# Projections and merge gates of a hybrid mixer computed with tokens on partitions, then transposed

### Which function is being tuned?

```python
def hybrid_mixer(h, w_in, ..., w_proj_a, w_proj_b, w_out):
    proj = h @ w_in                       # 1024 -> 512 + 768 + 24 + 1536 + 2048 columns
    q_a, kv_a, gate_a, qkv_b, merge = jnp.split(proj, IN_SPLITS, axis=-1)
    ...
    kc = compress(k_cmp, cmp_pos_k, cmp_w1_k, cmp_w2_k)
    vc = compress(v_cmp, cmp_pos_v, cmp_w1_v, cmp_w2_v)
    o_a = g_a[..., 0:1] * o_cmp + g_a[..., 1:2] * o_sel + g_a[..., 2:3] * o_win
    y_a = o_a.transpose(0, 3, 1, 2, 4).reshape(B, S, NSA_Q_DIM) @ w_proj_a
    ...
    o_b = stick_breaking(qkv_b[0], qkv_b[1], qkv_b[2])
    y_b = o_b.transpose(0, 2, 1, 3).reshape(B, S, SB_HEADS * hd) @ w_proj_b
    merge = merge.reshape(B, S, 2, D_MODEL)
    y = jax.nn.sigmoid(merge[:, :, 0]) * y_a + jax.nn.sigmoid(merge[:, :, 1]) * y_b
    return y @ w_out
```

### What was edited?

Five projections (`cmp`, `nq`, `kk`, `bq`, `bk`) and the merge gates and the two output projections `ya`, `yb` are made by `tok` in place of `feat`. The five projections are then copied by ScalarE to an SBUF buffer, turned by four transposes into a second bank, and moved out as before. For `cmp` and `kk` only one copy of each head's columns is multiplied (256 columns), and the copy is doubled as ScalarE moves it; the loads from memory stay as they were. The gated sum y is made with tokens on partitions and turned by two times four transposes, with one move each, before the output projection. The slots in which work is issued are moved: `kk`, `vv`, `bq`, `bv` and the merge gates earlier, `ya` and `yb` earlier, with two slots more in block 0 and one more in block 1.

```diff
--- before.py
+++ after.py
@@ -78,8 +78,13 @@
 NEXT_SLOTS = len(SUM_SLOTS) + len(PLE_SLOTS) + len(MLA_SLOTS) + ATT_SLOTS + len(OUT_SLOTS) + 2 + PQ_SLOTS
 
 
-HYBRID = (dict(nsa=(9, 11, 13, 15), sb=(17, 22), ya=26, yb=30, n=33),
-          dict(nsa=tuple(range(9, 17)), sb=tuple(range(17, 21)), ya=26, yb=28, n=31))
+HYBRID = (dict(nsa=(9, 11, 13, 15), sb=(17, 22), mg=((17, 18), (19, 20), (21, 22), (23, 24)), ya=26, yb=30, n=35),
+          dict(nsa=tuple(range(9, 17)), sb=tuple(range(16, 20)), mg=((15, 16), (17, 19), (21, 22), (23, 26)), ya=24,
+               yb=27, n=32))
+
+
+TURNED = (("cmp", 512, (2,), True), ("nq", 0, (3, 4), False), ("kk", 1024, (5,), True), ("bq", 1816, (7, 10), False),
+          ("bk", 2328, (11, 12), False))
 LAST_SLOTS = len(SUM_SLOTS) + len(PLE_SLOTS) + len(RMS_SLOTS) + HYBRID[0]["n"]
 HEADS = (((0, 2, 4, 6), (1, 3, 5, 7)), ((0, 2), (4, 6), (1, 3), (5, 7)))
 NSA_BEFORE = (0, 2 * len(HEADS[0]))
@@ -281,6 +286,9 @@
               lk=[c(512) for _ in range(2)], z1=[c(512) for _ in range(4)], sg=[c(4, P) for _ in range(4)],
               ckin=c(2, 16, 2, 8))
     B = [b0, b1]
+    for X in B:
+        X["tmp"] = [X["yT"][:, 4 * i:4 * i + 4, :].rearrange("p k t -> p (k t)") for i in range(2)]
+    TMP = dict(cmp=1, nq=0, kk=1, bq=0, bk=1)
     c = carve(arena[:, 2 * D:])
     F = dict(hid=c(FC, T))
 
@@ -759,7 +767,8 @@
             if part == 0:
                 key_w["out"] = take(rows(a["w_out_2"][0], half * 512, 512), KC, 512)
             if half == 0 and part == 0:
-                pe.wait_ge(sem("yT"), 2 * tb + 2)
+                for h in range(2):
+                    moved(pe, f"yT_{tb}_{h}")
             w, rec = key_w["out"]
             nm = f"mix2_{tb}_{half}"
             tok(nm, B[tb]["yT"], w, slice(0, P), 512, KC, ks=range(4 * part, 4 * part + 4))
@@ -798,17 +807,24 @@
             def last(hs, e, j):
                 return hs[e] >= H - 2 and j == tb
 
-            def proj(nm, c0, part):
-                name = f"{nm}_{tb}"
+            def proj(nm, c0, part, parts, twice):
+                name = f"{nm}t_{tb}"
                 if part == 0:
                     pend[nm] = take(rows(w_in, c0, 512), KC, 512)
-                    open_(name)
                 w, rec = pend[nm]
-                for e in (2 * part, 2 * part + 1):
-                    ins = feat(bank(name), e * P, w, xT, slice(e * P, (e + 1) * P), range(KC), KC, cols(tb))
-                if part == 1:
-                    close(ins, name)
+                n_ = KC // parts
+                if twice:
+                    w = w.rearrange("p k (s e d) -> p k s e d", s=4, e=2)[:, :, :, 0, :]
+                tok(name, xT, w, cols(tb), 256 if twice else 512, KC, ks=range(part * n_, (part + 1) * n_))
+                if part == parts - 1:
                     last_use(rec, name)
+
+            def turn(nm, src):
+                moved(pe, f"{nm}t_{tb}")
+                o = open_(f"{nm}_{tb}")
+                for k in range(4):
+                    ins = nc.tensor.transpose(o[:, k * P:(k + 1) * P], src[:, k * P:(k + 1) * P], ident[:, :])
+                close(ins, f"{nm}_{tb}")
 
             def nS(g):
                 if g == 0:
@@ -904,12 +920,9 @@
                 nm = f"mg_{tb}_{m}"
                 if part == 0:
                     pend["mg"] = take(rows(w_in, 3352 + (m % 2 * 2 + m // 2) * 512, 512), KC, 512)
-                    open_(nm)
                 w, rec = pend["mg"]
-                for e in (2 * part, 2 * part + 1):
-                    ins = feat(bank(nm), e * P, w, xT, slice(e * P, (e + 1) * P), range(KC), KC, cols(tb))
+                tok(nm, xT, w, cols(tb), 512, KC, ks=range(4 * part, 4 * part + 4))
                 if part == 1:
-                    close(ins, nm)
                     last_use(rec, nm)
 
             def merge(nm, w_dram, src, half):
@@ -917,11 +930,7 @@
                     pend[nm] = take(rows(w_dram, 0, D), 4, D)
                 w, rec = pend[nm]
                 name = f"{nm}_{tb}_{half}"
-                o = open_(name)
-                for e in range(4):
-                    ins = feat(o, e * P, w, src, slice((half * 4 + e) * P, (half * 4 + e + 1) * P), range(4), 4,
-                               slice(0, P))
-                close(ins, name)
+                tok(name, src, w, slice(0, P), 512, 4, slice(half * 512, half * 512 + 512))
                 if half == 1:
                     last_use(rec, name)
 
@@ -966,12 +975,15 @@
                     transposes("xT6", yt, KC, tb, xn_ready[tb], 1)
                 if i == 2:
                     await_T("xT6", tb)
-                for nm, c0, s in (("cmp", 512, 2), ("nq", 0, 4), ("kk", 1024, 6), ("bq", 1816, 12), ("bk", 2328, 14)):
-                    if i in (s, s + 1):
-                        proj(nm, c0, i - s)
+                for x, (nm, c0, at, twice) in enumerate(TURNED):
+                    if i == at[-1] + 2:
+                        turn(nm, X["tmp"][TMP[nm]])
+                for nm, c0, at, twice in TURNED:
+                    if i in at:
+                        proj(nm, c0, at.index(i), len(at), twice)
                 if i in (8, 9):
                     compress(i - 8)
-                if i == 10:
+                if i == 6:
                     w, rec = take(rows(w_in, 1536, 280), KC, 280)
                     tok(f"vv_{tb}", xT, w, cols(tb), 280, KC)
                     last_use(rec, f"vv_{tb}")
@@ -994,19 +1006,21 @@
                         for x in range(4):
                             ins = mm(o[:, x * CW:(x + 1) * CW], X["qT"][r, x, :], N["kc"][r, x // 2, :])
                         close(ins, nm)
-                if i == 16:
+                if i == 13:
                     pend["bv"] = take(rows(w_in, 2840, 512), KC, 512)
-                if i in (16, 17):
+                if i in (13, 14):
                     w, rec = pend["bv"]
-                    tok(f"bv_{tb}", xT, w, cols(tb), 512, KC, ks=range(4 * (i - 16), 4 * (i - 16) + 4))
-                    if i == 17:
+                    tok(f"bv_{tb}", xT, w, cols(tb), 512, KC, ks=range(4 * (i - 13), 4 * (i - 13) + 4))
+                    if i == 14:
                         last_use(rec, f"bv_{tb}")
-                        pe.wait_ge(sem("cprobs"), tb + 1)
-                        nm = f"cT_{tb}"
-                        o = open_(nm)
-                        close(nc.tensor.transpose(o[:, 0:P], N["cE"].rearrange("p h n -> p (h n)"), ident[:, :]), nm)
-                if 18 <= i < 26:
-                    mg((i - 18) // 2, i % 2)
+                if i == 17:
+                    pe.wait_ge(sem("cprobs"), tb + 1)
+                    nm = f"cT_{tb}"
+                    o = open_(nm)
+                    close(nc.tensor.transpose(o[:, 0:P], N["cE"].rearrange("p h n -> p (h n)"), ident[:, :]), nm)
+                for m, at in enumerate(plan["mg"]):
+                    if i in at:
+                        mg(m, at.index(i))
                 for half in range(2):
                     if i == plan["ya"] + half:
                         moved(pe, f"nO_{tb}")
@@ -1014,6 +1028,13 @@
                     if i == plan["yb"] + half:
                         moved(pe, f"bO_{tb}")
                         merge("yb", a["w_proj_b_2"][0], X["obT"], half)
+                    if i == plan["yb"] + 2 + half:
+                        pe.wait_ge(sem("y"), 2 * tb + half + 1)
+                        nm = f"yT_{tb}_{half}"
+                        o = open_(nm)
+                        for k in range(4):
+                            ins = nc.tensor.transpose(o[:, k * P:(k + 1) * P], X["sg"][2 * half][:, k, :], ident[:, :])
+                        close(ins, nm)
                 if tb == 1 and i in ADA_AT:
                     ada_load(ADA_AT[i])
                 yield f"hybrid {i}"
@@ -1484,13 +1505,21 @@
                 if i == 1:
                     act.wait_ge(sem("mod_ready"), 1)
                     evac_norm("xT6", 0, tb)
-                if i == 4:
+                for nm, _, at, twice in TURNED:
+                    if i == at[-1] + 1:
+                        t = X["tmp"][TMP[nm]]
+                        if twice:
+                            evac(f"{nm}t_{tb}", t.rearrange("p (s e d) -> p s e d", s=4, e=2),
+                                 lambda ps: split(4, HD)(ps).unsqueeze(2).broadcast_to([P, 4, 2, HD]))
+                        else:
+                            evac(f"{nm}t_{tb}", t, whole)
+                if i == 5:
                     nm = f"cmp_{tb}"
                     ps = split(4)(full(act, nm))
                     lo = 0 if tb else 1
                     step.go(f(N["kcv"][0:HD, :, cols(tb)], ps[0:HD, :, :], ACT.Copy))
                     free(f(N["kcv"][HD:P, :, tb * P - 1 + lo:(tb + 1) * P - 1], ps[HD:P, :, lo:P], ACT.Copy), nm)
-                if i == 6:
+                if i == 7:
                     evac(f"nq_{tb}", X["qT"], split(4))
                 if i == 8:
                     evac(f"kk_{tb}", X["kk"], split(4))
```

(22 more changed lines are left out.)

### What does the profiler show before the change?

One profiled execution on the slowest core, in us unless ns is written; L12 is line 12 of the kernel. 1 busy time (PEld: TensorE's weight loads), 2 busy tenths in 40 slices (PEclk: granted clock), 3 DMA queues, 4 the chain that ended last, 5 costly groups with the idle time before them and its releaser, 6 DMA issues.

```text
span 2267.9 us, 25061 instructions
## 1 busy us (share of the span) xinstructions
PE 1718.3 (76%) x9720; PEld 1411.5 (62%) x9720; DVE 1214.9 (54%) x3088; ACT 902.8 (40%) x1288; POOL 605.9 (27%) x569
## 2 busy tenths in 40 slices
PE   8995854555677787567778746769877779989998
PEld 6545854555556676455666645558776558868863
DVE  3646686786544558964555796554543355610001
ACT  1111554545545644463464445455663313410000
POOL 1001343444433332343334335543323100000000
PEclk9998976767788798579888867887997888999999
DMA  7637999999999999999999999999999777764340
GB/s 267 247 130 275 379 397 414 414 392 403 394 417 414 414 416 405 414 386 416 414 413 417 411 415 392 410 412 404 413 410 413 286 259 269 271 223 149 112 188 35
DMA packets 183336, 777.21 MB, mean 343 GB/s; under 512 B 11585, under 2 KB 19329, under 8 KB 115889
## 3 DMA queue, kind: packets, MB, share of 16 engines
q0 software_dynamic: 74720, 539.80, 58.2%
q1 hardware_dynamic: 107920, 235.15, 28.2%
q10 hardware_dynamic: 576, 0.66, 0.1%
HBM read 774.52 MB, written 1.05 MB: 342 GB/s over the span
## 4 chain that ended last, share of the span: by engine, by line
PE 45%; DMA 29%; DVE 14%; ACT 5%; POOL 3%; issue 3%; another core or an unknown queue 1%; DVEq 0%; SPq 0%; POOLq 0%; ACTq 0%
PE bank L315 35%; DMA arena<-in_uv,eidx 24%; PE bank L533 10%; DVE arena L1820 4%; POOL arena L1176 3%; DMA ring<-in_w_in_2r 3%; ACT arena L1191 3%; DMA ring<-in_peer_w_q 2%; DVE y_tok L1753 1%; DVE y_tok L1749 1%; ACT L1191 1%; DVE y_tok L1786 1%; DVE y_tok L1787 1%; DVE y_tok L1783 1%
## 5 line engine op out<-in xcount | busy, mean ns | idle before, releaser
L533 PE MATMUL bank<-ident,arena 128*128 128x128 f32 x4096 | 678.0, 334 | 423.1 <-ACT arena L1191 422.7
L533 PEld LDWEIGHTS bank<-ident,arena 128*128 128x128 f32 x4096 | 603.2, 175 | 499.3 <-ACT arena L1191 488.1
L1176 POOL DMA_INDIRECT arena<-in_uv,eidx x512 | 586.1, 1145 | 1148.3 <-PE bank L533 892.8
L1820 DVE CUSTOM_DVE_ANT_0 arena<-arena,x_tok 128x1024 f32<-128x1024 f32 x512 | 621.8, 1224 | 485.5 <-DMA arena<-in_uv,eidx 485.2
L1191 ACT ACTIVATE arena<-arena,coef 128x1024 f32<-128x1024 f32 x512 | 559.8, 1141 | 273.2 <-DVE coef L1831 272.9
L315 PE MATMUL bank<-xT,ring 128*128 128x128 f32 (+2 forms) x3104 | 469.0, 314 | 72.7 <-DMA ring<-in_peer_w_q 32.6
L315 PEld LDWEIGHTS bank<-xT,ring 128*128 128x128 f32 (+1 forms) x3104 | 432.7, 198 | 107.1 <-issue 34.5
L1191 ACT ACTIVATE glu<-dots 128x2 f32<-128x2 f32 x256 | 52.0, 203 | 433.1 <-DVE dots L1820 427.8
L315 PE MATMUL bank<-ring,xT 128*128 128x512 f32 (+3 forms) x384 | 158.6, 566 | 2.5 <-DMA ring<-in_w_in_2r 2.5
L1191 ACT ACTIVATE arena<-bank 128x256 f32<-128x256 f32 (+1 forms) x62 | 30.1, 491 | 294.1 <-PE bank L315 288.9
L1191 ACT ACT_TABLE_LOAD x109 | 139.8, 1283 | 2.7 <-PEq L2283 0.8
(11 more groups left out here) (238 smaller groups left out, 1122.3 us busy)
## 6 DMA issues: line engine op xcount, KB each, us to landing
ring<-in_w_in_2r SPq DMA_DIRECT2D x20, 2048.0 KB, 21.3
ring<-in_peer_w_q SPq DMA_DIRECT2D x16, 2048.0 KB, 28.2
ring<-in_w_ada SPq DMA_DIRECT2D x12, 2048.0 KB, 8.4
ring<-in_ple_w_gate SPq DMA_DIRECT2D x8, 2048.0 KB, 28.0
ring<-in_a_w_in SPq DMA_DIRECT2D x6, 2048.0 KB, 11.8
ring<-in_w_ffn_gate SPq DMA_DIRECT2D x5, 2048.0 KB, 7.9
ring<-in_w_ffn_up SPq DMA_DIRECT2D x5, 2048.0 KB, 9.6
ring<-in_w_ffn_down SPq DMA_DIRECT2D x5, 2048.0 KB, 7.9
```

What stands on the lines that cost most here:

```text
L533: ins = nc.tensor.matmul(bank(f"pe{l}_{tb}_{c // 4}")[:, (c % 4) * P:(c % 4 + 1) * P], gath[:, s, D + c * P:D + (c + 1) * P], ident[:, :], ...
L1176: pool.indirect_dma_start(gath[:, i % SLOTS, :], None, a["uv"], bass.IndirectOffsetOnAxis(ap=eidx[:, tb, i:i + 1], axis=0)).then_inc(sem(f ...
L1820: v.tensor_tensor_reduce(out=gath[:, s, 0:D], in0=gath[:, s, 0:D], in1=xt[:, tb, :], scale=1.0, scalar=0.0, op0=ALU.mult, op1=ALU.add, acc ...
```

### How fast was the old version?

| | before |
|---|---|
| median of 3 runs | 2270.54 us (2270.10 to 2274.78) |
| profiled execution | 2269.6 us, span 2267.9 us |
| granted TensorE clock, mean | 0.847 of full speed |
| TensorE matmul busy | 1718.3 us (76%) |
| VectorE busy | 1214.9 us (54%) |
| ScalarE busy | 902.8 us (40%) |
| GpSimd busy | 605.9 us (27%) |
| DMA | 777.21 MB, mean 343 GB/s |

### What happened to the run time?

Change in run time: +0.74%.

| | before | after |
|---|---|---|
| median | 2270.54 us (5 runs, 2269.67 to 2275.36) | 2287.43 us (5 runs, 2286.00 to 2295.28) |
| ratio | | 1.0074, 95% interval 1.0055 to 1.0093 |
| span of the profiled execution | 2267.9 us | 2288.1 us |

The kernel became slower by about 17 us. The forecast was 2263 us, and 8 in 10 between 2256.5 and 2270.

The account below looks back on a forecast made before the run. The prediction took TensorE to bound block 1's mixer: -11.0 us of products plus 4.6 us of transposes and hop gave -6.4 us, and moved slots gained 1 us, for 2263 us, 8 in 10 between 2256.5 and 2270.

Parts of the forecast that it names:

- The change acts only in block 1's mixer.: Block 0's mixer sits in a DMA-saturated gather window (share 1.02), nothing expected there; block 1's mixer runs alone, all gain there.
- TensorE is the bound there, so matmul time saved is time saved, and the moved slots are worth about 1 us.: Block 1's mixer: TensorE busy 20.00 of 20 us, DMA at 0.80; earlier vv and half of bq gain 1 us on balance.
- The strongest way to the other side is the early `bq` load, about 8 us of idle time, 2272 us.: Weight ring: bq's load ahead of compression weights, some 8 us idle versus 4.2, plus projection waits; about 2272 us, no separate chance.
- The wait for `kk` that I named: Weight ring: kk's load still waits for an adaLN slot and, in the adverse case, lands no sooner than before.
- The new products save 11.0 us and their turns (the transposes) and the serial hop of y cost 4.6 us: -6.4 us.: Block 1's mixer: projections and gates save 2.5 us, ya/yb 0.7, cmp/kk 7.8; transposes add 3.1, the hop about 1.5.
- 11.0 less 3.1 us for the turns: Block 1's mixer: 11.0 us of matmul savings against seven groups of four added transposes at 0.44 us, 3.1 us.

### Why was the prediction wrong?

**The main cause of the slowdown, 2270.5 us to 2287.4 us, is the new order in which weights are taken, not the new form of the products.** In the new order `kk`, `vv`, `bq`, `bk`, `bv`, the merge gates and the output projections are taken earlier, and `bq` is split around other weights. With the products left as they were and only their slots changed the kernel took 2295.1 us, 1.0102 (1.0082 to 1.0121) of the kernel before; with the new products in about the old slots it took 2271.5 us, 0.9996 (0.9979 to 1.0013).

**"The change acts only in block 1's mixer."** Right as far as the traces show: the mixer of block 0 lies in a window where the DMA engines are saturated (share 1.02 before and after), and block 1's mixer began at 1836.9 us in place of 1835.2 us. Of the 20 us between the two profiled executions 17.6 us are in that mixer.

**"TensorE is the bound there, so matmul time saved is time saved, and the moved slots are worth about 1 us."** This is the step that failed. TensorE was busy 171.4 of the mixer's 187.1 us, but, as I now read it, because its work filled the gaps of everything else: the ring of weights, VectorE's sums and the chain of attention steps. I took its small waits before (4.2 us for weights, 3.6 us for a VectorE sum) as a sign of slack in the ring, but such waits do not show the slack; it depends on how long each slot is held. The change takes the weights of `bq` in slot 7 and finishes with them in slot 10, with both compression weights between. `bk`, four loads later, goes into the same ring slot: its load was issued as the second half of `bq` ended (1900.1 us), and TensorE stood until 1907.83 us. Waits for weights went from 4.2 to 16.6 us. With the second half of `bq` put right behind the first the kernel took 2281.2 us in place of 2287.4, and its mixer 194.9 us in place of 204.7. With block 1's merge gates and output projections back in their old slots as well it took 2275.3 us.

**"The strongest way to the other side is the early `bq` load, about 8 us of idle time, 2272 us."** I had the place about right, and the reason and the size wrong. I looked at when the load of `bq` is issued, not at when its slot comes free. The wait for `kk` that I named stayed as it was (4.2 us before, 4.1 us after); the waits that came were for `vv`, `bq`, the second compression weights and above all `bk`. The waits for weights alone grew by 12.4 us, ScalarE's share of the waits by 4.4 us, and I gave any slowdown of more than 0.2% a chance of 0.10.

**"The new products save 11.0 us and their turns (the transposes) and the serial hop of y cost 4.6 us: -6.4 us."** The sum was right about TensorE's work, and wrong about what it buys. With both kernels in the new order, the old products took 2295.1 us and the new ones 2287.4 us; the mixer's busy time was 177.1 and 169.1 us at a nearly equal granted clock (0.89 and 0.90), the idle time 35.8 and 35.6 us. That is 8 us of matmul time, where the forecast had 11.0 less 3.1 us for the turns, and 7.6 us of the median. In the old order the same operations gave nothing, 2271.5 us: busy time fell by 2.1 us only, as the granted clock fell from 0.92 to 0.89, and idle time rose by 4.1 us. So of the 8 us some 6 went into a lower clock, by the difference of these figures, and 4 into waits. The waits can be followed: TensorE reached the load of `kk` earlier and waited for it, and with `bk` one slot earlier it reached the end of VectorE's adaLN sum (5.95 us of work in that slot) with nothing to do, and waited 5.6 us where it had waited 1.9. When I put half of `bv` over that sum, one slot earlier than before, the wait there went from 5.6 to 2.0 us, a new one of 5.7 us for ScalarE opened where that work had been, and the kernel was slower, 2279.1 us.

**What I left out of the sum: the clock.** The matmuls of the kernel before, in the new order, were busy 177.1 us in place of 171.4 us. In the changed kernel four matmuls of 512 columns take 3.60 us at a granted clock of 1.00 (2.4 GHz), and 5.57 us right after the 6.63 us wait, where the mean granted clock is 0.65, part of the stretch at 1.2 GHz. The rows, after (us, busy us of TensorE, its weight loads, VectorE, ScalarE and GpSimd, TensorE clock, DMA share, GB/s), the first two from inside the wait:

```profile
1901.00:1904.00 3.00, 0.20 (x2) 0.01 (x1) 2.83 (x8) 0.72 (x4) 0.00 (x0) 1.00 0.92 298
1905.00:1907.80 2.80, 0.00 (x0) 0.00 (x0) 0.34 (x2) 0.00 (x0) 0.00 (x0) 0.50 1.05 391
1907.83:1913.20 5.37, 5.37 (x8) 2.38 (x9) 0.00 (x0) 0.00 (x0) 0.00 (x0) 0.65 1.05 385
1916.20:1919.70 3.50, 3.50 (x11) 1.54 (x10) 0.00 (x0) 0.00 (x0) 0.00 (x0) 1.00 1.05 387
```

So in this trace the wait for weights cost its 6.6 us and another 2.0 us behind it. The Trainium skill, page "TensorE: Matmul & The Clock Gate", section "HAM oscillation — how this bites in real kernels", describes the same: where TensorE waits for DMA between bursts of matmuls, the next burst starts at the lower clock. The last two rows agree, 0.65 behind the wait and 1.00 later.

A wait is not the only place where the clock fell. In every kernel here the second group of the compression's matmuls, which move 16 columns, ran at the lower clock. In the changed kernel the clock fell within a 2.1 us wait for their weights; in the kernel before and in the one with the two halves of `bq` together it fell with TensorE busy all the time. The rows of the latter, with no wait from 1876 to 1896 us:

```profile
1876.00:1886.00 10.00, 10.00 (x59) 7.31 (x58) 1.92 (x10) 3.71 (x6) 0.00 (x0) 1.00 0.74 234
1886.00:1896.00 10.00, 10.00 (x46) 9.41 (x45) 4.27 (x11) 5.29 (x12) 0.00 (x0) 0.50 1.05 388
```

In the kernel before, the first group of those matmuls took 3.64 us and the second, of as many, 7.01 us. The product behind them pays too: with the halves of `bq` together the first four matmuls of `bk` took 5.38 us without a wait, against 5.57 us in the changed kernel. What putting the halves together gave back of the clock was on the second half of `bq`, 3.60 in place of 5.21 us: 1.8 us over both. With the new products in the old slots the clock fell once more where TensorE had not stopped, and four matmuls of `bk` took 5.18 us:

```profile
1898.40:1910.00 11.60, 11.60 (x56) 6.96 (x56) 4.32 (x17) 2.18 (x6) 0.00 (x0) 1.00 1.02 365
1911.00:1914.00 3.00, 3.00 (x5) 1.26 (x5) 1.84 (x8) 2.06 (x6) 0.00 (x0) 0.50 1.03 381
```

**What stays open.** Why the clock was lower with the new products in the old slots is not shown: part of it follows waits and part does not, and idle time alone does not order the kernels (a granted clock of 0.90 both with 24.0 and with 35.6 us of idle time in the mixer). The last 3.8 us of mixer time between the changed kernel with both edits (`bq` together, gates and output projections late: 192.9 us) and the new products in the old slots (189.1 us) were not isolated either. In the run with the old products and the new slots ScalarE's moves of four projections stood two slots earlier than in the changed kernel; the waits were the same ones but for `vv` (none in place of 1.8 us) and `bq` (4.8 in place of 1.9 us), so I put nothing down to it. That the kernel with the new products in the old slots lost 7.6 us by taking `bv` one slot earlier, and not only moved its idle time, is explained by its trace for about half: its mixer was 3.9 us longer, 3.8 us of it idle time. The one it is compared with, `bv` in its old slots, had been profiled in an execution of 2275.4 us, 3.9 us above its median.

### What carries over to other kernels?

In a ring of weight buffers count for how long each slot is held, from the load to the last use, and look at the load that comes one ring length later: a projection split around other weights stalls its successor, however early it was begun. A busy engine in a woven schedule is not yet the bound: before counting a shorter product as gain, look at what the other engines do in the same slot, since the time uncovered may turn into a wait, and at the granted clock, which can take back what the shorter product saved. When a change alters both the operations and their order, price the two apart; here the operations were worth 8 us in the one order and nothing in the other, and the order cost 24 us with the old products and 16 us with the new ones.

### What did the runs show of the hardware that I had not expected?

With 512 columns moving in place of 128 a full projection needs a quarter of the records, and TensorE's busy time with weight loads in the mixer fell from 146 to 105 us, yet the matmul time of such a projection at the full clock fell by only 5% (7.31 to 6.95 us): nearly all of the weight loads had run beside the matmuls already. The halved column count of `cmp` and `kk` was the only large saving, from 8.92 and 9.04 us to 5.37 and 5.41 us with the new products in the old slots, all of them partly at the lower clock. And the clock term is not small: 20 us of additional idle time came with 5.7 us of additional busy time for the same matmuls, and in the kernel before 16 matmuls of 16 columns took 3.64 us at the one level of the clock and 7.01 us at the other, with TensorE busy all the time as it fell.
